# Loading and normalising the near tokens first, moving early low parts to VectorE, and spreading row factors with fp32r products

### What does this kernel compute?

```python
def layer(x, cvec, attend, latent, st_f, st_b, w_mod, b_mod, norm1_g, norm2_g, w_in, ...):
    sh1, sc1, g1, sh2, sc2, g2 = adaln(cvec, w_mod, b_mod)      # silu(cvec) @ w_mod + b_mod, split in 6
    h = rmsnorm(x, norm1_g) * (1 + sc1) + sh1
    out, ak, av, st_f, st_b = mixer(h, w_in, b_gate, q_g, k_g, ml_g, w_out, attend, latent, st_f, st_b)
    x = x + g1 * out
    h = rmsnorm(x, norm2_g) * (1 + sc2) + sh2
    x = x + g2 * conv_ffn(h, w_up, conv_w, conv_b, w_down)
    return x, ak, av, st_f, st_b
...
# in mlstm_scan, per chunk, head and direction
        inter = b + m0[..., None]
        m = jnp.maximum(inter, jnp.max(dmat, axis=-1))
        w_inter = jnp.exp(inter - m)
        s = jnp.einsum('bhtd,bhsd->bhts', qc, kc) * jnp.exp(dmat - m[..., None])
        num = (jnp.einsum('bhts,bhse->bhte', s, vc)
               + w_inter[..., None] * jnp.einsum('bhtd,bhde->bhte', qc, C0))
        den = jnp.sum(s, axis=-1) + w_inter * jnp.einsum('bhtd,bhd->bht', qc, n0)
        h = num / jnp.maximum(jnp.abs(den), jnp.exp(-m))[..., None]
```

### Which lines change?

The tokens are loaded in two parts, near ones first, the far ones amid adaLN blocks 2 and 3. The near tokens are multiplied by the norm while adaLN block 0 is summed; ScalarE then applies gain and shift on its way to the high part, and VectorE does the same into a temporary before it subtracts. The far tokens get their own squares, sums and norm, and their gates and value tiles come after the near ones. GpSimd makes no low parts any more. The order of the adaLN blocks 4 to 10 among the other work moves back by some places, the ring of split slices has ten places instead of nine, and the scan rows of the gates lie in other tiles. In the mixer, the rows and the picking matrix are split into fp32r parts once, each spread is two fp32r products, and VectorE reads two of its three thirds from PSUM; only the last 150 columns are copied to SBUF.

```diff
-S, S_MIX, S_END = 9, 10, 14
+S, S_MIX, S_END = 10, 10, 14
...
-def early_on_pool(i):
-    return i % 2 == 1 and i < GATE_N + KT
...
         def _(sp):
+            sp.dma_start(cols[:, :], io["cols"]).then_inc(cols_in, 16)
             for j in range(4):
-                sp.dma_start(xT[:, 2 * j:2 * j + 2, :], io["xT"][:, 2 * j:2 * j + 2, :]).then_inc(x_in[j], 16)
+                sp.dma_start(x_near[:, 2 * j:2 * j + 2, :], io["xT"][:, 2 * j:2 * j + 2, 0:NEAR]).then_inc(near_in[j], 16)
+            w.load(sp, PLACE["m", 3, 2] + 1)
+            for j in range(4):
+                sp.dma_start(x_far[:, 2 * j:2 * j + 2, :], io["xT"][:, 2 * j:2 * j + 2, NEAR:]).then_inc(far_in[j], 16)
             w.load(sp, PLACE["m", MOD_BLOCKS - 1, KT - 1] + 1)
...
-            def low_far(k):
-
-                pool.wait_ge(far_shifted, k + 1)
-                pool.tensor_tensor(h_far[:, k, 1, :], xT[:, k, NEAR:], h_far[:, k, 0, :].bitcast(F32), ALU.subtract).then_inc(h_lo_far, 1)
-
-            w.pool(pool, range(6))
-            for k in range(KT):
-                low_far(k)
-                w.pool(pool, {5: [7], 7: [9]}.get(k, []))
...
+            def far_sums():
+
+                pe.wait_ge(mod_read, 4)
+                for j in range(KT // 2):
+                    pe.wait_ge(far_added, j + 1)
+                    mm = pe.matmul(spare[:, 0:FAR], ones[:, :], far_sum[j], start=(j == 0), stop=(j == KT // 2 - 1))
+                mm.then_inc(far_summed, 1)
...
             pe.wait_ge(mod_read, 2)
-            mod_slices(3, range(3))
+            row_at = {(0, 2): [0], (0, 4): [1], (1, 1): [2], (1, 3): [3], (1, 4): [4], (2, 0): [5], (2, 2): [6], (2, 3): [7]}
             for k in first:
-                gates([k])
-                for t in range(3):
+                gates_near(k)
+                for t in range(NT):
                     token_tile(MV, t, kv_bank(t), False, [k])
-                if k == 0:
-                    mod_slices(3, range(3, 5))
-                if k == 1:
-                    mod_slices(3, range(5, KT))
+                    mod_slices(3, row_at.get((k, t), []))
+                if k == 2:
                     mod_columns(2, 3)
-            for t in range(3, KV_BANKS):
-                token_tile(MV, t, kv_bank(t), False, first)
-            gates(rest)
-            for t in range(KV_BANKS):
+            for k in rest:
+                gates_near(k)
+                mm = token_tile(MV, 0, kv_bank(0), False, [k])
+                if k < KT - 1:
+                    token_tile(MV, 1, kv_bank(1), False, [k])
+            mm.then_inc(kv_done, 1)
+            token_tile(MV, 1, kv_bank(1), False, [KT - 1]).then_inc(kv_done, 1)
+            far_sums()
+            for t in range(2, NT):
                 token_tile(MV, t, kv_bank(t), False, rest).then_inc(kv_done, 1)
-            kv_block(MV, KV_BANKS)
+            pe.wait_ge(kv_read, 1)
+            for k in range(KT):
+                gates_far(k)
+                mm = token_tile(MV, NT, kv_bank(NT), False, [k])
+            mm.then_inc(kv_done, 1)
+            kv_block(MV, NT + 1)
...
+            def high_near(k):
+
+                act.wait_ge(normed, k + 1)
+                act.wait_ge(gained, k // 4 + 1)
+                act.activation(h_near[:, k, 0, :], x_near[:, k, :], ACT.Identity, bias=shift_of(k), scale=gain[:, k:k + 1]).then_inc(h_hi, 1)
...
+            def norm(k):
+
+                dve.tensor_tensor(x_near[:, k, :], x_near[:, k, :], rstd[:, 0:NEAR], ALU.mult).then_inc(normed, 1)
...
+            def low_near(k):
+
+                dve.wait_ge(normed, k + 1)
+                dve.tensor_scalar(h_now[k % 2], x_near[:, k, :], gain[:, k:k + 1], shift_of(k), ALU.mult, ALU.add).then_inc(shifted, 1)
+                dve.wait_ge(shifted, k + 1)
+                dve.wait_ge(h_hi, k + 1)
+                dve.tensor_tensor(h_near[:, k, 1, :], h_now[k % 2], h_near[:, k, 0, :].bitcast(F32), ALU.subtract).then_inc(h_lo_near, 1)
...
-            mod_block(0)
-            w.dve(dve, range(4))
+            mod_block(0, range(KT // 2))
+            dve.wait_ge(rstd_done, 1)
+            for k in range(KT // 2):
+                mod_block(0, [KT // 2 + k])
+                norm(k)
+            w.dve(dve, range(1))
             gain_of(0)
...
             def spread(n):
 
+                if n == 0:
+                    pe.wait_ge(rows_low_set, 1)
+                pe.wait_ge(pick_set, 2 if n else 1)
                 if n >= 2:
                     pe.wait_ge(bc_read, n - 1)
-                pe.matmul(bank(0, n, NR), pick[:, n, :], rows[:, :], start=True, stop=True).then_inc(bc_done, 1)
+                    pe.wait_ge(dm_done, n - 1)
+                    pe.wait_ge(qw_done, n - 1)
+                pe.matmul(bank(0, n, NR), pick_exact[:, n, :], rows_high, start=True, stop=False)
+                pe.matmul(bank(0, n, NR), pick_exact[:, n, :], rows_low, start=False, stop=True).then_inc(bc_done, 1)
...
-                act.activation(bc[n % 3], bank(0, n, NR), ACT.Copy).then_inc(bc_read, 1)
+                act.activation(bc[n % 3], bank(0, n, NR)[:, 2 * OWN:], ACT.Copy).then_inc(bc_read, 1)
...
-                    op = dve.scalar_tensor_tensor(out=dm[n % 2][:, t, :], in0=bc[n % 3][:, 0:OWN], scalar=a, in1=causal[:, n % 2, t, :],
+                    op = dve.scalar_tensor_tensor(out=dm[n % 2][:, t, :], in0=bank(0, n, OWN), scalar=a, in1=causal[:, n % 2, t, :],
...
-                dve.tensor_tensor(qw[n % 2], q_ml[:, n // 2, :], bc[n % 3][:, OWN:2 * OWN], ALU.mult).then_inc(qw_done, 1)
+                dve.tensor_tensor(qw[n % 2], q_ml[:, n // 2, :], bank(0, n, NR)[:, OWN:2 * OWN], ALU.mult).then_inc(qw_done, 1)
```

More of the change, by code:

```diff
@@ L160, in mod_turn @@
     return (MOD_ON_TENSOR if b in MOD_ON_TENSOR else MOD_ON_VECTOR).index(b)
-def early_on_pool(i):
-    return i % 2 == 1 and i < GATE_N + KT
-def count(which, i, value=True):
-    return sum(1 for j in range(i + 1) if which(j) == value)
 class Links:
@@ L259, in wait_low @@
         else:
-            pool = early_on_pool(i)
-            eng.wait_ge(self.lo_pool if pool else self.lo_dve, count(early_on_pool, i, pool))
+            eng.wait_ge(self.lo_dve, i + 1)
     def act(self, act, slices):
@@ L269, in act @@
             act.activation(self.parts(i)[0], raw, ACT.Copy).then_inc(self.hi_act, 1)
[L271 to L275, removed]
     def dve(self, dve, slices):
         for i in slices:
[L279 to L285, removed]
+            dve.wait_ge(self.hi_act, i + 1)
+            hi, lo = self.parts(i)
+            dve.tensor_tensor(lo, self.raw_at(PLACE["w", i]), hi.bitcast(F32), ALU.subtract).then_inc(self.lo_dve, 1)
     def wait_late(self, eng, q):
@@ L386, in project @@
         ak_sum = sb("pj_ak_sum", [P, NT, AH])
[L387 to L390, removed]
+        own_flat, res_flat = (keep[name][:, :, :].rearrange("p h n -> p (h n)")[0:RW, :] for name in ("o_gate", "q_ml"))
+        nat_flat = keep["qT"][:, 0, :, :].rearrange("p h n -> p (h n)")[0:RW, 0:2 * OWN + 2 * P]
+        nat = nat_flat[:, 0:3 * OWN].rearrange("p (i n) -> p i n", i=3)
+        nat_wide = nat_flat[:, 2 * OWN:]
+        own = own_flat[:, 0:2 * OWN].rearrange("p (i n) -> p i n", i=2)
+        tiny = own_flat[:, 2 * OWN:2 * OWN + 8]
+        res = res_flat[:, 0:3 * OWN].rearrange("p (i n) -> p i n", i=3)
         two = ps("pj_two", 2 * BLK)
@@ L397, in project @@
         small_in = sem("pj_small_in")
-        x_in = [sem(f"pj_x_in{j}") for j in range(4)]
+        near_in = [sem(f"pj_near_in{j}") for j in range(4)]
+        far_in = [sem(f"pj_far_in{j}") for j in range(4)]
         silu_c = sem("pj_silu_c")
@@ L403, in project @@
         rstd_done = sem("pj_rstd_done")
+        far_squared = sem("pj_far_squared")
+        far_added = sem("pj_far_added")
+        far_summed = sem("pj_far_summed")
+        far_rstd = sem("pj_far_rstd")
+        normed = sem("pj_normed")
+        gained = sem("pj_gained")
+        shifted = sem("pj_shifted")
         mod_row = sem("pj_mod_row")
@@ L445, in project @@
         KV_BANKS = 5
+        far_sq = [x[:, NEAR:] for x in sq]
+        far_sum = [rstd[:, NEAR:], scratch[:, 3 * TOK:3 * TOK + FAR], scratch[:, 3 * TOK + FAR:3 * TOK + 2 * FAR], far_sq[0]]
+        h_now = [x[:, 0:NEAR] for x in sq]
         ones, ident = keep["ones"], mats[:, MATS["ident"]]
@@ L552, in _ @@
                 pe.wait_ge(added, j + 1)
-                for c in range(2):
-                    at = slice(c * BLK, (c + 1) * BLK)
+                for at in (slice(0, BLK), slice(BLK, NEAR)):
                     mm = pe.matmul(two[:, at], ones[:, :], sq_sum[j % 2][:, at], start=(j == 0), stop=(j == KT // 2 - 1))
@@ L564, in gate_product, with gates_near, gates_far @@
                 return three(pe, out, w.parts(i, at), (h[:, k, 0, tokens], h[:, k, 1, tokens]), first, last)
[L566 to L577, removed]
+            def gates_near(k):
+                if k % 4 == 0:
+                    w.wait_low(pe, k // 4)
```

(174 more changed lines are left out.)

90 lines of the change are left out of this document (50 added, 40 removed).

### What does the profiler show before the change?

The page is one execution under the profiler, slowest core; times in us unless marked ns, Lnnn a source line. Parts: engine busy times, 40 slices in busy tenths (PEclk is TensorE's granted clock), DMA queues, the critical chain, the costliest instruction groups (busy, mean ns, idle before and its releaser), DMA issues. The chain is left out here.

```text
span 490.4 us, 7401 instructions; the slowest of 8 cores (485.0 to 490.4 us)
## 1 busy us (share of the span) xinstructions
PE 456.5 (93%) x2741; PEld 382.8 (78%) x2741; DVE 359.2 (73%) x638; ACT 230.1 (47%) x387; POOL 66.2 (14%) x74
## 2 busy tenths in 40 slices
PE   0878999999999999999989989978799999999997
PEld 0314588887888998888868846758799999999997
DVE  1439798685898975667249985653887999999862
ACT  2536271434004764251032335545477768687740
POOL 0006142000000101121063102320000011110000
PEclk9987999999999999999999997999989999999999
DMA  8988838704465893336079234426947677678601
GB/s 227 323 272 264 254 126 245 251 0 173 128 216 171 266 332 132 94 116 221 0 179 188 100 122 132 145 53 210 313 168 290 231 288 268 249 267 267 239 1 51
DMA packets 26355, 92.85 MB, mean 189 GB/s; under 512 B 3012, under 2 KB 3908, under 8 KB 25808
## 3 DMA queue, kind: packets, MB, share of 16 engines
q1 hardware_dynamic: 25440, 90.41, 56.6%
q10 hardware_dynamic: 720, 1.45, 1.0%
q0 software_dynamic: 160, 0.52, 0.3%
HBM read 90.41 MB, written 1.96 MB: 188 GB/s over the span
## 5 line engine op out<-in xcount | busy, mean ns | idle before, releaser
L860 DVE SCALAR_TENSOR_TENSOR pj_mod_acc<-raw_slices,keep_csilu,pj_mod_acc 128x512 f32<-128x512 f32 x70 | 53.1, 759 | 12.7 <-DMA raw_slices<-in_stream 5.9
L313 PE MATMUL fi_acc<-fi_h,late_high_slices 128*128 128x296 f32 x192 | 51.4, 351 | 2.4 <-DVE fi_h L1858 2.4
L310 PE MATMUL fi_acc<-fi_h,late_low_slices 128*128 128x148 f32 x192 | 44.1, 237 | 0.0
L275 DVE TENSOR_TENSOR low_slices<-raw_slices,high_slices 128x512 fp32r<-128x512 f32 x53 | 35.1, 708 | 7.7 <-ACT high_slices L269 7.5
L313 PEld LDWEIGHTS fi_acc<-fi_h,late_high_slices 128*128 128x128 f32 x192 | 37.2, 194 | 2.7 <-DVE fi_h L1858 2.7
L269 ACT ACTIVATE high_slices<-raw_slices 128x512 fp32r<-128x512 f32 x58 | 34.6, 628 | 8.0 <-PE pj_unit L313 3.3
L310 PEld LDWEIGHTS fi_acc<-fi_h,late_low_slices 128*128 128x128 f32 x192 | 37.2, 196 | 0.0
L304 DVE TENSOR_TENSOR late_low_slices<-raw_slices,late_high_slices 128x1024 fp32r<-128x1024 f32 x25 | 30.1, 1220 | 7.9 <-ACT late_high_slices L297 7.5
L313 PE MATMUL fi_acc<-fi_g,late_high_slices 128*128 128x296 f32 x120 | 30.3, 341 | 0.0
L297 ACT ACTIVATE late_high_slices<-raw_slices 128x1024 fp32r<-128x1024 f32 x25 | 26.0, 1050 | 4.9 <-PE fi_acc L313 4.9
L310 PE MATMUL fi_acc<-fi_g,late_low_slices 128*128 128x148 f32 x120 | 27.6, 232 | 0.0
(11 more groups left out here) (311 smaller groups left out, 1256.1 us busy)
## 6 DMA issues: line engine op xcount, KB each, us to landing
raw_slices<-in_stream SPq DMA_DIRECT2D x116, 512.0 KB, 6.2
more_raw_slices<-in_stream SPq DMA_DIRECT2D x35, 512.0 KB, 6.6
tokens<-in_xT SPq DMA_DIRECT2D x4, 1024.0 KB, 12.8
mx_bias<-in_bias SPq DMA_DIRECT2D x8, 384.0 KB, 3.5
fi_x<-in_x_own SPq DMA_DIRECT2D x1, 592.0 KB, 5.7
mx_state<-in_start SPq DMA_DIRECT2D x1, 516.0 KB, 4.3
out_new_state<-mx_state SPq DMA_DIRECT2D x1, 516.0 KB
out_new_v<-values SPq DMA_DIRECT2D x1, 512.0 KB
```

The source lines that it names most:

```text
L275: return eng.tensor_tensor(lo, self.raw_at(PLACE["w", i]), hi.bitcast(F32), ALU.subtract)
L310: low = lambda: pe.matmul(out[:, 0:n], a[1], b[:, 0, :], start=False, stop=False)
L313: mm = pe.matmul(out, a[0], b, start=first, stop=last)
L860: dve.scalar_tensor_tensor(out=to, in0=raw, scalar=csilu[:, k:k + 1], in1=to, op0=ALU.mult, op1=ALU.add).then_inc(w.mod_used, 1)
```

### How fast was the old version?

| | before |
|---|---|
| time, median of 3 (lowest, highest) | 496.57 us (494.68, 513.39) |
| profiled execution: time; span of the slowest core | 492.23 us; 490.4 us |
| spans of the eight cores | 485.0 to 490.4 us |
| PE busy | 456.5 us (93%) |
| DVE busy | 359.2 us (73%) |
| ACT busy | 230.1 us (47%) |
| POOL busy | 66.2 us (14%) |
| DVE busy from 40 to 50 us | 9.96 us |
| moved by DMA | 92.85 MB, 189 GB/s |

### What was predicted before the run?

TensorE, busy in 93% of the span, was taken to bound the kernel. 496.6 us less 4 (start) and 2 (mixer) gave 490.6, put at 490 us as the start may compound a little; range 483.5 to 497.

### Did it help?

Slower: a run takes 0.96% more time than it did.

| | changed kernel |
|---|---|
| time, median (lowest, highest) | 503.58 us (498.0, 560.29), beside 496.25 us of the kernel before |
| ratio to the kernel before | 1.0096, 95% interval 1.0058 to 1.0135 |
| profiled execution: time; spans of the eight cores | 499.32 us; 491.9 to 497.4 us |
| PE, DVE, ACT, POOL busy on the slowest core | 463.9, 355.7, 220.3, 47.6 us |
| granted clock, mean of the cores in the profiled execution | 0.966 (before 0.978) |

The kernel became about 1% slower, where 1.3% faster was forecast. In some executions the cores of one die show a lower granted clock and a longer time; the medians hold these, the ratios leave them out. TensorE is still busy in 93% of the span.

What follows compares the result with a forecast made beforehand.

Steps and rivals of the forecast that it cites:

- The first gate product near 37 us, 9 us earlier: At the start: the first gate product, at 45.93 us before, was to come near 37 us, 9 us earlier.
- the deferred load: At the start: loading 640 of 1024 tokens first defers 1.57 MB, bringing block 1's last adaLN slices about 5 us earlier.
- normalising beside block 0: At the start: near tokens normalised beside adaLN block 0 take 3 to 4 us off the 13.6 us before the first gate product.
- Net gain of the start 4 us: The earlier start, less postponed work and VectorE's cost, was to gain 4 us net, bounds 0 to 9.
- postponed work: After the start: block 3's three row slices, about 2.7 us, and the far squares' sums, about 2.6 us, only come later.
- waits on VectorE: Second half of near tokens: VectorE and ScalarE need about 2.6 us per slice against TensorE's 2.4, costing 1 to 2 us.
- a wait of 0.98 us: TensorE's wait at 59.07 us, 0.98 us long, which the prediction said may vanish.
- The mixer, 2 us: Mixer spreads, about 6 us in sequence, halve by two fp32r products, 3 us less; counted 2 us for VectorE and bank.
- The clock as a constant: Whole kernel: the sum had no term for a clock change; postponed row slices were priced at the full clock.
- The way to a slower kernel: VectorE carries 13 us late through values and keys, TensorE waits, about 502 us; slower by over 2% had chance 0.07.

### Why was the prediction wrong?

**Main cause.** The kernel was forecast 6 us faster (490 us, range 483.5 to 497) and measured 1% slower (ratio 1.0096, interval 1.0058 to 1.0135). Two waits of TensorE and the half clock around them (stretches with a granted clock of 0.50) outweighed what it gained. First, VectorE takes the columns of adaLN block 8 from TensorE right ahead of the sum of block 9; it stands there 3.18 us for a product that TensorE does only after its third attention key tile, so the low parts of the weights for the attention's values come late and TensorE waits 3.06 us. Second, in the attention TensorE waits 2.10 us for ScalarE in both kernels; in the changed one the clock was at half for 13.7 us around its end on seven of eight cores, before for 3.4 to 6.8 us, also on seven. The stages show each by itself, the whole time only both together. With the take moved behind the sum the first wait vanished on every core, and the stretch from the attention's keys to the mixer fell from 67.9 to 63.0 us; the ratio to the kernel before fell from 1.0096 to 1.0052, inside the noise. With that and the second wait filled by products that nobody reads, the attention stage fell from 54.6 to 49.2 us and the ratio to 0.9951 (0.9908 to 0.9993). The kernel before gained 0.4% from the same filling alone, and the two are level: 0.9951 and 0.9959. So even with both waits cured, the change gained nothing that the time shows: against the kernel before with the filling, its median core reached the mixer 2.1 us earlier and lost that at half clock by the end.

**The first gate product near 37 us, 9 us earlier: right in the number, by luck in the parts.** It came at 35.1 us in the median core, 9.0 us earlier. But the last products of adaLN block 1 started only 2.8 us earlier (29.7 instead of 32.5 us), where 5 us were forecast from the deferred load, and from there to the first gate product it took 5.5 us instead of 11.4 us, 5.9 us less where 3 to 4 us were forecast from normalising beside block 0. Which part of the change did what was not run apart.

**Net gain of the start 4 us: too high, and not what its own terms add up to.** Of 9 us earlier, 2.7 and 2.6 us were postponed work, 1 to 2 us waits on VectorE, and a wait of 0.98 us might vanish: that leaves 1.7 to 3.7 us. Measured, the keys of the recurrent part began 2.0 us earlier. From the first gate product to these keys TensorE took 65.5 us before and 72.8 us after on core 0. By the starts of its products, the row slices of block 3 took 2.3 us more in that stretch (3.0 us of work, less a wait of 0.7 us that did vanish) and the sums of the far squares 2.3 us; both were foreseen. The 1 to 2 us for waits on VectorE did not come (idle 0.0 us). In their place the first products of gates and values took 2.6 us more: on this core the clock was at half from 33.2 to 40.1 us, and the first gate product ran at 35.1 us.

**The order of the adaLN blocks: left out.** The sum has no term for it, and the largest loss ahead of the mixer lies in it: 5.5 us from the attention's keys to the mixer, of which 2.9 us are idle and 1.7 us clock; 0.6 us stay with the take moved. The sum of block 8, which also moved there, thus cost 0.6 us at most; it filled time in which VectorE stood before (a wait of 4.80 us). Only its take, one instruction of 0.16 us, stood in the wrong place.

**The mixer, 2 us: half of it.** Eight spreads were put at 6 us and to be halved. From the start of a spread to the next product it took 0.94 us before, 7.5 us for eight, and 0.60 us after. This saves 2.6 us of TensorE's busy time between the mixer's start and the attention, near the 3 us forecast. 1.6 us go back: a wait of 1.1 us for the split rows ahead of the first spread, and one of 1.5 us where the attention's first scores need a bank that VectorE still reads, against one of 1.1 us before. With the new mixer alone that stretch took 33.8 us where the clock stayed up, with the old one 34.8 us.

**The clock as a constant: the step that failed most.** The sum put it at nothing, without a reason. Over the executions that the comparisons use, the cores' mean granted clock was 0.979 in the kernel before and 0.968 in the changed one. As an estimate, 1.1% of 490 us is 5.4 us, about the whole loss. With the take alone moved it was still 0.968; with the take moved and the attention's wait filled it was 0.980, and in the kernel before with the filling 0.985.

**The way to a slower kernel** was named as 13 us of new work on VectorE (nearer 15 us by the row's time per element that it was worked out from), which would make TensorE wait for low parts and adaLN columns and give 502 us. The number nearly came (1.0096 times 496.25 us is 501 us), but by another way. VectorE's busy time fell, from 359.2 to 355.7 us in all, and from 74.1 to 71.1 us in the first 110 us. Three passes over the near tokens took 18.0 us of its time; before, the low parts of these tokens alone took 10.9 us, and the multiplication of all tokens 12.2 us. VectorE did hold TensorE up, but by its order.

**What stays open.** Why the half clock lasted longer in the changed kernel. The instant of the fall against the end of the 2.10 us wait goes with its length: 0.3 to 0.9 us ahead of it, 13.7 us (seven cores of the changed kernel); 0.7 to 1.0 us behind it, 6.8 us (four cores of the kernel before); 1.7 to 2.1 us behind it, 3.4 us (three). With the take moved, which shifts all that follows, it was 17.1 us at 1.0 us ahead (two cores), 13.7 us at 0.3 to 0.9 us ahead (three), and 6.8 us from 0.2 us ahead to 0.5 us behind (three). The Trainium skill, TensorE: Matmul & The Clock Gate, section "What's actually happening", says that what watches TensorE's activity runs freely and is not restarted by a kernel. By that, such a difference would be one of phase; these traces agree in that one and the same wait met the fall at different instants on different cores. But seven of eight cores of the changed kernel fell alike, and its clock was lower in all executions compared. At the mixer's start the half clock went with the new start and order and not with the mixer: seven of eight cores had it with either mixer, against two or three with the old start. What in the start ties the phase to the change was not tried.

### What carries over to other kernels?

On a kernel that TensorE bounds, look for every wait of TensorE of 1 to 3 us and price it with the clock behind it: around one of 2.10 us the stage took up to 6.8 us more here (56.0 instead of 49.2 us). A wait that can't be removed may be filled with products that nobody reads. When work moves between stages, place its smallest consumer too: ask what an in-order engine stands on, not only how much it has to do.

### What was not expected of the hardware?

- The log weights of the mixer (`mx_dm`) took half the time when VectorE read the spread row from PSUM: 363 ns instead of 696 ns in the mean. The cause is GpSimd. Timelines of VectorE and GpSimd, core 2 of the kernel before, then of the changed kernel:

```profile
254.93 0.65 DVE L1492 SCALAR_TENSOR_TENSOR mx_dm<-mx_bc,keep_w_cols,mx_causal 128x148 f32<-128x148 f32 x2
260.07 1.72 DVE L1492 SCALAR_TENSOR_TENSOR mx_dm<-mx_bc,keep_w_cols,mx_causal 128x148 f32<-128x148 f32 x2
...
255.44 1.70 POOL L1229 TENSOR_TENSOR mx_kw<-tokens,keep_w_cols 128x896 f32<-128x896 f32 x1 [1.44 <-PE mx_singles L1271]
259.65 1.70 POOL L1229 TENSOR_TENSOR mx_kw<-tokens,keep_w_cols 128x896 f32<-128x896 f32 x1 [2.52 <-PE mx_singles L1271]
```

```profile
263.13 0.64 DVE L1577 SCALAR_TENSOR_TENSOR mx_dm<-mx_big,keep_w_cols,mx_causal 128x148 f32<-128x148 f32 x2
...
262.70 1.70 POOL L1298 TENSOR_TENSOR mx_kw<-tokens,keep_w_cols 128x896 f32<-128x896 f32 x1 [2.18 <-PE mx_singles L1346]
```

  With both tensors in SBUF a pair took 0.65 us where GpSimd stood still for all but the last 0.14 us, and 1.72 us while GpSimd ran (260.07 us lies inside 259.65 to 261.35 us). With one of them in PSUM a pair took 0.64 us although GpSimd ran. All sixteen of the core say the same: before, nine that met no GpSimd instruction took 362 ns in the mean and six that ran beside one 1252 ns; after, ten that ran beside one took 362 ns. The Trainium skill, GPSIMD Engine Reference, section "Key points", says that VectorE contends with GpSimd for SBUF when it has two SBUF inputs; the traces agree, at 0.65 against 1.72 us.
- At the mixer's start too, the length of the half clock went with the instant of the fall, in both mixers: when it fell 1.6 to 2.3 us after the mixer's first product it lasted 6.8 to 10.2 us, and 3.4 us when it fell 2.4 to 3.3 us after it.
